# Value stage of an expert-retrieval kernel: high halves of the values two blocks ahead, low halves of the gated activations one block later

### What does this kernel compute?

```python
def peer_ffn(x, w_q, sub_keys, u_tab, v_tab):
    # expert (B, L, HEADS, 16): the experts that each token picked; gate: their softmax weights
    def per_head(hargs):
        e, g = hargs
        act = jax.nn.gelu(jnp.einsum('ld,lkd->lk', xb, u_tab[e]), approximate=False)
        return jnp.einsum('lk,lkd->ld', act * g, v_tab[e])
    ...
h = layer_norm(DEEPNORM_ALPHA * h + y, ln2_g[l], ln2_b[l])
```

### What was edited?

ScalarE makes `ex_v_hi` of blocks 0 and 1 before its loop, and from then on `ex_v_hi` of block n+2 after `ex_gated_hi` of block n; before, it made `ex_v_hi` of block n+1 there. VectorE makes `ex_gated_lo` of block n-1 in step n, behind the gating of block n and ahead of `add_row` of block n-1; before, it made `ex_gated_lo` of block n in step n, after `add_row` of block n-1. SyncE's loads of the values move two blocks forward in its order. No operation is added or left out.

```diff
--- before.py
+++ after.py
@@ -2398,6 +2398,7 @@
     TILES_IN = DENSE // P
     UNITS = [(half, t) for t in range(TILES_IN) for half in range(2)]
     SLOTS = ROWS = 8
+    VALUES_AHEAD = 2
     ORDER = (NT - 1,) + tuple(range(NT - 1))
     with ExitStack() as ctx:
         v32, wt, g32, grid = incoming.v, incoming.weights, incoming.gated, incoming.grid
@@ -2437,16 +2438,24 @@
         with nc.Block() as block:
             @block.sync
             def _(sp):
+                def load_values(n, m):
+                    sp.wait_ge(s["v_lo"], n - (RING - 1))
+                    incoming.load_values(sp, n, m)
+
                 def load(n, m):
 
                     sp.wait_ge(s["gated_lo"], n - (RING - 1))
                     incoming.load_hidden(sp, n, m)
                     if m % 2:
                         incoming.load_weights(sp, n - 1, m - 1)
-                    sp.wait_ge(s["v_lo"], n - (RING - 1))
-                    incoming.load_values(sp, n, m)
-
-                over_blocks(sp, RING, BLOCKS, load)
+                    if not isinstance(n, int) or n + VALUES_AHEAD < BLOCKS:
+                        load_values(n + VALUES_AHEAD, m + VALUES_AHEAD)
+
+                for n in range(RING, RING + VALUES_AHEAD):
+                    load_values(n, n)
+                over_blocks(sp, RING, BLOCKS - RING, load)
+                for n in range(BLOCKS - RING, BLOCKS):
+                    load(n, n)
                 sp.wait_ge(s["used"], 1)
                 sp.dma_start(gain[:, :], a["ln2_g"].partition_broadcast(P)).then_inc(s["gb_in"], 16)
                 sp.wait_ge(s["gated"], BLOCKS)
@@ -2481,17 +2490,27 @@
 
             @block.scalar
             def _(act):
-                def step(n, m):
+                def high_values(n, m):
                     act.wait_ge(v_in[m % RING], arrived(n, m))
                     if m >= SLOTS:
 
                         act.wait_ge(s["used"], n - (SLOTS - 1))
                     nc.scalar.activation(vs[0][:, m % SLOTS, :], v32[:, m % RING, :], ACT.Copy)\
                         .then_inc(s["v_hi"], 1)
+
+                def step(n, m):
+
                     act.wait_ge(s["gated"], n + 1)
+                    if m >= SLOTS:
+
+                        act.wait_ge(s["used"], n - (SLOTS - 1))
                     nc.scalar.activation(gs[0][:, m % SLOTS, :], g32[:, m % RING, :], ACT.Copy)\
                         .then_inc(s["gated_hi"], 1)
-
+                    if not isinstance(n, int) or n + VALUES_AHEAD < BLOCKS:
+                        high_values(n + VALUES_AHEAD, m + VALUES_AHEAD)
+
+                for n in range(VALUES_AHEAD):
+                    high_values(n, n)
                 run(act, step)
                 for turn in range(NT):
                     act.wait_ge(s["var_ready"], turn + 1)
@@ -2530,7 +2549,10 @@
                         grid[:, :, bass.ds(n, 1), :].rearrange("p s o t -> p s (o t)")
                     nc.vector.tensor_tensor(kept_part, kept_part, kept, ALU.mult).then_inc(s["gated"], 1)
                     if m:
-                        add_row(n - 1, m - 1 if m > 1 else 0)
+                        low_gated(n - 1, m - 1)
+                        add_row(n - 1, m - 1)
+
+                def low_gated(n, m):
                     dve.wait_ge(s["gated_hi"], n + 1)
                     nc.vector.tensor_tensor(gs[1][:, m % SLOTS, :], g32[:, m % RING, :], gs[0][:, m % SLOTS, :],
                                             ALU.subtract).then_inc(s["gated_lo"], 1)
@@ -2540,6 +2562,7 @@
                 nc.vector.tensor_scalar(own[:, :], acc[:, NT - 1, :], ALPHA, None, ALU.mult)\
                     .then_inc(s["row_added"], ROWS)
                 run(dve, step)
+                low_gated(BLOCKS - 1, BLOCKS - 1)
                 add_row(BLOCKS - 1, BLOCKS - 1)
                 dve.wait_ge(s["row_added"], BLOCKS + ROWS)
                 link = Chain(dve, s["fin_steps"])
```

### What does the profiler show before the change?

The page is one execution under the profiler, slowest core; times in us unless marked ns, Lnnn a source line. Parts: engine busy times, 40 slices in busy tenths (PEclk is TensorE's granted clock), DMA queues, the critical chain, the costliest instruction groups (busy, mean ns, idle before and its releaser), DMA issues. The chain is left out here.

```text
span 2681.5 us, 43225 instructions
## 1 busy us (share of the span) xinstructions
PE 2468.1 (92%) x14297; PEld 1388.1 (52%) x14297; DVE 1772.8 (66%) x3385; ACT 991.2 (37%) x1739; POOL 1240.1 (46%) x740
## 2 busy tenths in 40 slices
PE   5999998987999999988979999998999799999997
PEld 2444443444777777775434555555555444444442
DVE  5133032037777777763250688898989699999999
ACT  4222222223333333332312344336888433333332
POOL 4312312313121222211504476766666588888885
PEclk9999999998999999989989999999999899999998
DMA  5302311221000000001313377787999799999996
GB/s 185 107 27 67 94 32 63 63 82 50 14 23 32 31 31 31 8 0 63 101 53 130 113 254 246 258 272 232 354 382 341 255 332 334 335 334 332 333 334 239
DMA packets 174308, 440.24 MB, mean 164 GB/s; under 512 B 17408, under 2 KB 83584, under 8 KB 174096
## 3 DMA queue, kind: packets, MB, share of 16 engines
q1 hardware_dynamic: 132752, 288.20, 31.1%
q0 software_dynamic: 36864, 134.23, 15.2%
q10 hardware_dynamic: 4608, 16.78, 1.5%
HBM read 395.11 MB, written 44.04 MB: 164 GB/s over the span
## 5 line engine op out<-in xcount | busy, mean ns | idle before, releaser
L1821 POOL TENSOR_TENSOR hid_u_lo<-hid_u,hid_u_hi 128x1024 bf16<-128x1024 f32 x128 | 295.1, 2306 | 191.7 <-ACT hid_u_hi L1805 187.2
L149 PE MATMUL bank<-hT_hi,hid_u_hi 128*128 128x384 bf16 x1024 | 335.2, 327 | 17.0 <-POOL hid_u_lo L1821 5.7
L2510 POOL TENSOR_TENSOR ex_v_lo<-ex_v,ex_v_hi 128x1024 bf16<-128x1024 f32 x128 | 306.2, 2392 | 79.2 <-ACT ex_v_hi L2489 79.2
L149 PE MATMUL bank<-hT_lo,hid_u_hi 128*128 128x384 bf16 x1024 | 335.0, 327 | 0.0
L149 PE MATMUL bank<-hT_hi,hid_u_lo 128*128 128x384 bf16 x1024 | 334.8, 327 | 0.0
L204 POOL TENSOR_TENSOR ret_w_lo<-ret_w_raw,ret_w_hi 128x1024 bf16<-128x1024 f32 x72 | 152.8, 2154 | 375.4 <-ACT ret_w_hi L199 375.4
L2468 PE MATMUL bank<-ex_v_hi,ex_gated_hi 128*128 128x512 bf16 x768 | 290.7, 378 | 10.2
L2468 PE MATMUL bank<-ex_v_hi,ex_gated_lo 128*128 128x512 bf16 x768 | 290.9, 379 | 0.0
L2468 PE MATMUL bank<-ex_v_lo,ex_gated_hi 128*128 128x512 bf16 x768 | 290.9, 379 | 0.0
L2531 DVE TENSOR_TENSOR ex_gated<-ex_gated,ex_grid 128x128 f32<-128x128 f32 x128 | 281.6, 2200 | 0.0
L2492 ACT ACTIVATE ex_gated_hi<-ex_gated 128x384 bf16<-128x384 f32 x128 | 66.9, 522 | 341.0 <-DVE ex_gated L2531 341.0
(11 more groups left out here) (495 smaller groups left out, 5721.6 us busy)
## 6 DMA issues: line engine op xcount, KB each, us to landing
hid_u<-in_peer_u SPq DMA_DIRECT2D x128, 512.0 KB, 4.9
ex_v<-in_peer_v SPq DMA_DIRECT2D x128, 512.0 KB, 5.5
ret_w_raw<-in_w_ret SPq DMA_DIRECT2D x60, 512.0 KB, 4.3
expert_hidden<-hid_gelu SPq DMA_DIRECT2D x128, 192.0 KB, 4.1
ex_gated<-expert_hidden SPq DMA_DIRECT2D x128, 192.0 KB, 4.4
dn_w_raw<-in_w_dn SPq DMA_DIRECT2D x36, 512.0 KB, 3.5
expert_weights<-ex_grid ACTq DMA_DIRECT2D x32, 512.0 KB, 9.5
ex_weights<-expert_weights SPq DMA_DIRECT2D x64, 256.0 KB, 4.6
```

The source lines that it names most:

```text
L149: last = nc.tensor.matmul(out, left[l], right[r], start=start and i == 0, stop=stop and i == len(PASSES) - 1)
L1821: self.nc.gpsimd.tensor_tensor(self.us[1][:, m % 2, :, :], self.u32[:, m % RING, :, :], self.us[0][:, m % 2, :, :], ALU.subtract).then_inc ...
L2510: nc.gpsimd.tensor_tensor(vs[1][:, n % SLOTS, :], v32[:, n % RING, :], vs[0][:, n % SLOTS, :], ALU.subtract).then_inc(s["v_lo"], 1)
```

### What were the times without the change?

| what | value |
|---|---|
| time, median of 3 runs | 2686.21 us (2684.33 to 2687.21) |
| profiled execution | span 2681.5 us |
| TensorE busy in the span | 2468.1 us (92%) |
| VectorE busy | 1772.8 us (66%) |
| GpSimd busy | 1240.1 us (46%) |
| ScalarE busy | 991.2 us (37%) |
| first and last `ex_v_lo` (L2510) start | 2131.6 us, 2655.0 us |

### What was expected?

GpSimd's 2.13 us and VectorE's 2.0 us, run one after the other, were taken to bound each block at 4.13 us. Sum: 2686.2 before + 0 steady state + 2 at the end = 2688 us, range 2676 to 2711 us.

### Faster or slower?

New time over old: 1.0025, so close to no change.

| what | before | after |
|---|---|---|
| time, median | 2684.60 us (9 runs, 2680.62 to 2687.21) | 2690.86 us (9 runs, 2688.81 to 2691.76) |
| ratio after to before, 95% interval | | 1.0025 (1.0016 to 1.0034) |
| span of the profiled execution | 2681.5 us | 2688.7 us |
| VectorE busy | 1772.8 us | 1715.0 us |
| stage: first gating (L2528, now L2547) to the first statistics of a TensorE bank | 2130.14 to 2662.10, 531.96 us | 2130.66 to 2669.24, 538.58 us |

The change costs 6.3 us by the medians, and the stage alone is 6.6 us longer in the profiled executions, one of each kernel; it begins 0.5 us later.

A forecast was written before the change was run, and what follows sets the result against it.

The forecast's parts named there:

- GpSimd and VectorE exclude each other: In each block, VectorE's second gating operation (L2531, 284 ns shortest, 2209 median) ends about 0.15 us after GpSimd's `ex_v_lo`.
- All four operations of VectorE exclude GpSimd's one: In each block, GpSimd's 2.13 us and VectorE's 2.0 us run one after the other and sum to 4.13 us.
- the 2.0 us given for VectorE: Time claimed for VectorE's four operations in a block, added to GpSimd's 2.13 us to make 4.13 us.
- The old cycle of gating, ScalarE and GpSimd: GpSimd runs ahead only until `ex_v_hi`, which still follows `ex_gated_hi`, stops it; then this cycle returns at the same length.
- 0 us in the steady state: Change expected over the steady blocks, as the same five operations must still pass in each block.
- The way to slower: GpSimd gets in before L2528, exposing both gating operations: 4.13 + 0.15 us a block, 19 us in all, 2707 us.
- Some 2 us at the end: TensorE stands one block further behind before the last sums are normalised: about 4.13 less 2.0, some 2 us.
- The loads, with a DMA share of 0.97: DMA at a share of 0.97 was claimed to leave little below 4.0 us a block.

### Why the time came out near the forecast, and which step failed

The measured outcome is a kernel 0.25% slower (ratio 1.0025, 95% interval 1.0016 to 1.0034; medians 2684.60 and 2690.86 us). The main cause is that the change makes the gate weights arrive late: SyncE loads them behind a wait for the low half of a gated block, and the change puts that low half into the next step. The load then goes out 4.6 us ahead of its need instead of 7.5 and takes 5.6 us. In every second block VectorE misses its place ahead of GpSimd, and the block takes 4.19 us or a little more instead of 4.13. With the weights loaded one block earlier and nothing else changed, 3.8 of the 6.6 us that the stage had grown by went away (ratio 1.0013); with the weights delayed in the old kernel alone, the ratio was 1.0016. With only the values made ahead and the low half left where it was, it was 1.0002. Of the rest, 1.9 us are a wait for TensorE at the end of the stage, and 0.9 us stay open.

The time of 2690.86 us lies close to the 2688 us that was forecast, but partly by luck: the forecast stood on a time before of 2686.2 us, which more runs put at 2684.60. As a change it was 2 us, and 6.3 were measured. The ratio lies just beyond the 0.2% at which the forecast called a kernel slower, which it had given 0.35 against 0.48 for less; the interval holds both.

Point by point:

- **GpSimd and VectorE exclude each other, and the 2.2 us of the second gating operation (L2531 before the change) are a wait for GpSimd: right for this pair.** With GpSimd's low half of the values cut to half its columns, L2531's median fell from 2209 to 282 ns though it was not touched.
- **All four operations of VectorE exclude GpSimd's one, the times sum to 4.13 us, and this sum sets the block: wrong.** This is the step that failed. The row addition keeps its accumulator in PSUM, and it ran beside GpSimd's low half of the values with no loss (1.28 and 2.14 us side by side). With the weights early and GpSimd held back until VectorE had made the low half just ahead of the row addition, the same five operations passed in 3.88 us a block, and the kernel took 2652.38 us, ratio 0.9891. Nor do the durations add up to the 2.0 us given for VectorE: 0.41, 0.28, 1.27 and 0.55 us are 2.51. The 2.0 us is what is left of 4.13, with neighbours that overlap by some 0.08 us and a first gating that runs partly behind GpSimd's start. The sum agreed with the block because VectorE's row addition and low half happened to fill the 1.73 us that the gating's end and ScalarE's two copies took before GpSimd could start again.
- **The old cycle of gating, ScalarE and GpSimd returns with the same length: right, and it is why the change brings no gain.** GpSimd ran ahead at 3.27 us a block for a few blocks, used up its lead and was then again released by the high half that follows each gating, where the next gating is due and the two collide. One block of lead does not change a loop whose every turn still hangs on the turn before.
- **0 us in the steady state: wrong in size.** From block 10 to block 127 the starts of GpSimd's low half spread over 487.79 us instead of 483.12, 4.7 us more. The loads that wait for a moved operation were not costed, above all the weights, which come for two blocks at once and are needed a block sooner than the rest.
- **The way to slower, GpSimd ahead of the first gating: it happened, for another reason and at a smaller price.** It came in every second block, through late weights and not through GpSimd's earlier input alone, and cost 0.06 us in most of these blocks and 0.14 in about a quarter of them, where 0.15 in each block was forecast. In a block of the first kind the two gating operations end 0.28 and 0.48 us behind GpSimd; before, GpSimd waited 0.27 us and the second gating ended 0.15 us behind it: 2.13 + 0.48 against 2.40 + 0.15.
- **Some 2 us at the end, as TensorE stands a block further behind: right.** VectorE waits 1.90 us for TensorE's first bank, and had no such wait before or with the low half left where it was.
- **The loads, with a DMA share of 0.97, leave little below 4.0 us a block: wrong.** At 3.88 us a block the DMA share was 1.05 at 389 GB/s, and TensorE was busy throughout.

The Trainium skill, in "SBUF — State Buffer", section "Who interferes with whom", says that a VectorE instruction with two SBUF inputs contends with a GpSimd instruction that reads SBUF, and that one with at most one SBUF input outside the 2-port modes does not. This case's traces agree with both: the gating, with both inputs in SBUF, took 284 ns alone and 2209 beside GpSimd, and the row addition, with one of its two tensors in PSUM, took 1.28 us beside GpSimd's low half of the values and 1.27 without.

### What carries over to other kernels?

When a semaphore is signalled later, list every queue that waits for it, loads above all: here a load that nobody meant to touch lost 3 of its 7.5 us of lead. Before adding up the times of two engines as exclusive, look for a place in a trace where each pair of operations does overlap, and see which operands lie in PSUM. When two chains end at the same moment, as VectorE's and ScalarE's did here, a trace does not say which one sets the pace. And a producer that is given its input earlier need not leave the loop it is in; if it collides with its neighbour, a wait that puts it beside an operation that it can overlap with may be worth more than a lead: here 33 us against none.

### What did the runs show of the hardware that was not expected?

VectorE's waits for GpSimd are recorded as busy time: in the kernel before it looked 100% busy, and with GpSimd held back to the row addition it did the same work at 78.28 us of 100. GpSimd's gather of a row (L2505, L2524 after the change) is also recorded with two lengths: 0.95 us where it started beside the row addition and 0.96 beside the gating, but 1.29 us in the changed kernel where it started beside the low half of the gated block, which has both inputs in SBUF; its mean rose from 954 to 1122 ns. The gating has both inputs in SBUF too, so that alone does not tell the two apart. The longer gather cost nothing here, as GpSimd then waited for its high half, and its mechanism was not tested.
